# The start of a streaming-encoder kernel: squares kept in PSUM, weight units loaded before modulation weights, a moved bias copy and unread products

## Chip, cores and metric

One core of a Trainium2 chip runs the whole program once. The metric is device microseconds of that core, from the runs of the unchanged kernel: 1278.83 us is the median of three (1278.3 to 1287.64). The profile is of one further execution.

## What is computed

One layer of an encoder trunk on x (1024 positions, 1024 features), float32. The vector c gives six modulation vectors, each input goes through a root-mean-square norm, and a first projection feeds four mixers. Cut to what this case needs:

```python
cond = jax.nn.silu(c)
mod = cond @ w_ada[l] + b_ada[l]
sh1, sc1, g1, sh2, sc2, g2 = [m[:, None, :] for m in jnp.split(mod, 6, axis=-1)]
h = rms_norm(x, norm1_g[l]) * (1.0 + sc1) + sh1     # x / sqrt(mean(x*x) + eps) * g
z = h @ w_in[l]
...
x = x + g1 * (y @ w_out[l])
h = rms_norm(x, norm2_g[l]) * (1.0 + sc2) + sh2
x = x + g2 * conv_glu(h, ffn_w_up[l], conv_w, conv_b, ffn_w_down[l])
return rms_norm(x, final_g)
```

A table of relative biases, `rel_bias`, is also spread into rows at the start (the bias rows); the attention mixers use them much later.

## The kernel before

Features lie on the 128 partitions, positions along the free dimension. x is thus eight tiles of 128 x 1024 (`x_sb`), loaded in four DMAs of two. Every product of the first projection is made in three parts to keep precision: a value is split into a high half, rounded by ScalarE, and a low half, the rest. A weight unit (128 columns of the projection for all features, 512 KB, `w_raw`) is split by ScalarE (`hi`, line 745) and GpSimd (`lo`, line 576: raw minus high, both in SBUF); an x tile by ScalarE (`h_tile`, line 781, writes `h_hi`) and VectorE (`rest`, line 1263, writes `h_lo`). Only the loads of SP bring weights in: `w_raw` has two places, so load n waits until low half n - 2 is made.

The start runs so. ScalarE squares the x tiles (line 759) into a ring of two SBUF buffers, `sq_x`; VectorE adds them into `sum_x` (line 1229). TensorE sums over the partitions (`row_sums`, line 1832), ScalarE takes the root (line 764), VectorE the reciprocal (line 1235), TensorE spreads it over the partitions (`spread`, line 1839), ScalarE copies it to `rms_x` (line 770). Beside this, VectorE multiplies the modulation weights of each tile by `cond` and sums them (`ada_tile`, line 1241, two products a tile, one for shift and one for scale; `w_ada0` holds two such pairs), and two operations of one column (lines 1247 and 1248, `shift_scale`) make shift and scale from the sums. `scaled` (line 1257) multiplies x, scale and `rms_x`.

TensorE then runs `first_units`: for each x tile the products of units 0 to 3 (6 + 6 + 4 + 6 = 22 products of 512 columns), so it needs remainder k of VectorE for tile k, and, at tile 0, each unit's low half in turn.

Every engine works off its own instructions in order; that order is written out by hand, with semaphores between engines. On VectorE it is: clearing the sum, two adds, the copy of the bias rows from PSUM (line 1269), six adds; modulation pair 0; reciprocal; first product of pair 1; shift and scale 0; `scaled` 0; second product of pair 1; remainder 0; and then for each tile i: shift and scale, `scaled`, a product of pair i + 1, remainder i, the other product. On ScalarE: `cond`, eight squares, root, `hi` 0 and 1, copy of the spread, `h_tile` 0, `hi` 2 and 3, the other seven `h_tile`, `hi` 4. On GpSimd: low halves 0 to 3, then a wait for the small parameters. On SP's queue: c, x, the bias table, three small loads, modulation pairs 0 and 1, units 0 and 1, a wait for the bias rows, nine small transfers (the bias rows out, eight parameters), pair 2, unit 2, pair 3, unit 3, pairs 4 to 7, units 4 and 5. `turn_over` (line 1815) are products whose result nobody reads; they stand around the later norms.

Of the kernel before, what the change touches and what calls it, by code (L numbers as in the profile page):

```python
# [24 lines left out]
P = 128  # L25
# [52 lines left out]
def build(nc, a, out):  # L78
    with ExitStack() as ctx:
        def at(name, shape, offset):  # L80
            return nc.alloc_sbuf_tensor_at(name, shape, F32, offset=BASE + offset)
# [40 lines left out]
        win_b = at("win_b", [P, 16 + S], RB + 4160)  # L122
        h2_hi = at("h2_hi", [P, KD, HALF], RB)
        h2_lo = at("h2_lo", [P, KD, HALF], RB + 16384)
        sq_x = at("sq_x", [P, 2, S], RB)
        sum_x = at("sum_x", [P, S], RB + 8192)
        rms_x = at("rms_x", [P, S], RB + 12288)
        h_t = at("h_t", [P, 2, S], RB)
# [304 lines left out]
        def load_queries(queue, b):  # L433

            for part in range(2):
                for j in range(2):
                    queue.dma_start(q_st[q_place(b)][HD * j:HD * j + HD, part],
                                  qk_dram.ap()[part, 0:HEADS].rearrange("h d s -> d h s")[:, :, P * b:P * b + P]
                                  ).then_inc(q_loaded[b % 2], 16)

        def raw_ready(n):

            return w_loaded[n % 2], 16 * (n // 2 + 1)
# [5 lines left out]
        def _(sp):  # L449
# [11 lines left out]
            def load(n):  # L461
                if n >= 2:
                    sp.wait_ge(w_lo_ready, n - 1)
                sp.dma_start(w_raw[:, n % 2], w[n]).then_inc(w_loaded[n % 2], 16)
# [3 lines left out]
            def load_ada(i):  # L468
                if i >= 2:
                    sp.wait_ge(ada_summed, 2 * (i - 1))  # L470
                for j in range(2):
                    sp.dma_start(w_ada0[:, i % 2, j], wa[:, KD * j + i]).then_inc(ada_w_first[i], 16)

            load_ada(0)
            load_ada(1)
            load(0)
            load(1)
            sp.wait_ge(bias_row_out, 1)
            sp.dma_start(f_dram.ap(), fbias[:]).then_inc(bias_row_stored, 16)
            for name, dst in (("mix_g", mix_g), ("fin_g", fin_g), ("conv_w", conv_w), ("gm_b", gm_b),  # L480
# [1 line left out]
                sp.dma_start(dst[:], a[name]).then_inc(params_loaded, 16)  # L482
            sp.dma_start(sinks[:], a["sinks"].partition_broadcast(P)).then_inc(params_loaded, 16)
            sp.dma_start(pool_s[:], a["pool_s"].partition_broadcast(P)).then_inc(params_loaded, 16)
            load_ada(2)
            load(2)
            load_ada(3)
            load(3)
            for i in range(4, KD):
                load_ada(i)  # L490
            load(4)
# [240 lines left out]
        def _(act):  # L732
# [7 lines left out]
            def hi(n):  # L740
                rs, rv = raw_ready(n)
                act.wait_ge(rs, rv)
                if n > N_FIRST:
                    act.wait_ge(unit_done, n - 1)
                act.activation(r(w_of(n)[0]), w_raw[:, n % 2], ACT.Copy).then_inc(w_hi_ready, 1)
# [8 lines left out]
            for n in range(KD):  # L754

                act.wait_ge(x_loaded[n // 2], 16)
                if n >= 2:
                    act.wait_ge(squares_added, n - 1)
                act.activation(sq_x[:, n % 2], x_sb[:, n], ACT.Square, scale=D ** -0.5).then_inc(squares_ready, 1)

            def root(m, bank, blocks=HB):

                act.wait_ge(mean_square, m + 1)
                act.activation(root_s[:, 0:blocks], ps[:, bank, 0:blocks], ACT.Sqrt, bias=eps[:]).then_inc(root_ready, 1)

            root(0, 4, NBLK)
            hi(0)
            hi(1)
            act.wait_ge(rms_spread, 1)
            act.activation(rms_x[:], ps[:, 4:6].rearrange("p b c -> p (b c)"), ACT.Copy).then_inc(rms_kept, 1)  # L770
            def split_tiles(t0, n0, count, hi_t, bias, after):

                for g in range(count):
# [447 lines left out]
        def _(dve):  # L1221
            def vlink(ins):
                link(dve, dve_chain, ins)


            def add_squares(n0, count, ring, acc):
                for n in range(n0, n0 + count):
                    dve.wait_ge(squares_ready, n + 1)
                    dve.tensor_tensor(acc, acc, ring[:, n % 2], ALU.add).then_inc(squares_added, 1)
                    dve.wait_ge(squares_added, n + 1)  # L1230
# [29 lines left out]
            def rest(i):  # L1260
# [2 lines left out]
                dve.scalar_tensor_tensor(out=r(h_lo[:, i]), in0=h_t[:, i % 2], scalar=mod[:, i:i + 1], in1=h_hi[:, i],  # L1263
                                         op0=ALU.add, op1=ALU.subtract).then_inc(norm_lo, 1)

            vlink(dve.memset(sum_x[:], 0.0))
            add_squares(0, 2, sq_x, sum_x[:])
            dve.wait_ge(bias_row_made, 1)
            dve.tensor_scalar(fbias[:].rearrange("p (a b) -> p a b", a=3), ps[0:8, 0:3, 0:384], 1.0, None,
                              ALU.mult).then_inc(bias_row_out, 1)  # L1270
            add_squares(2, KD - 2, sq_x, sum_x[:])
            dve.wait_ge(first_params_loaded, 16 * 3)
            vlink(dve.tensor_scalar(b_scale[:], b_ada[:, KD:2 * KD], 1.0, None, ALU.add))
            dve.wait_ge(cond_ready, 1)
            ada_tile(0, 0)
            ada_tile(0, 1)
            root(0, NBLK)
            ada_tile(1, 0)
            shift_scale(0)
            dve.wait_ge(rms_kept, 1)  # L1280
            scaled(0)
            ada_tile(1, 1)
            rest(0)
            for i in range(1, KD):
                shift_scale(i)
                scaled(i)
# [518 lines left out]
        def _(pe):  # L1805
# [10 lines left out]

            def over_features(m, count, bank, sums, blocks=HB):

                if m:
                    turn_over(8)  # L1820
                row_sums(count, bank, sums, blocks)
                if m:
                    turn_over(3)
                spread(m, bank, blocks)
                if m in (1, 3):
                    turn_over(11)
# [8 lines left out]
            def spread(m, bank, blocks=HB):  # L1835
# [4 lines left out]
                                      root_r[:, t:t + 1].to_broadcast([P, P]), ident[:])  # L1840
                tr.then_inc(rms_spread, 1)

            pe.wait_ge(consts_set, 3)
            pe.wait_ge(rel_loaded, 32)
            for i in range(3):
                last = pe.matmul(ps[0:8, i, 0:384], rel[:], onehot[:, 384 * i:384 * i + 384], start=True, stop=True)
            last.then_inc(bias_row_made, 1)
            over_features(0, KD, 4, sum_x, NBLK)
            pe.wait_ge(bias_row_out, 1)

            def first_units():
# [489 lines left out]
```

## Time and profile before

| | |
|---|---|
| median of three runs | 1278.83 us |
| the profiled execution, its own time | 1279.61 us |
| its span, first to last instruction | 1277.8 us |
| TensorE products busy | 1206.6 us, 94% |
| VectorE, ScalarE, GpSimd busy | 711.7, 576.5, 628.8 us |
| first units: TensorE's last product of them | 83 us |

The profile is one execution taken by the hardware profiler. A row of the timeline is a group of like instructions: start, length in us, engine, line of the kernel, operation, what it writes from what, count, and in brackets how long the engine stood idle before and what ended that. PE is TensorE, PEld its weight loads, DVE VectorE, ACT ScalarE, POOL GpSimd, SPq the queue of SyncE that issues loads. An engine that waits shows the wait in its next row; a float32 product of TensorE shows as two instructions.

### The profile page before, as it was taken

What the parts mean: (1) busy time and instruction counts of PE and PEld (TensorE: products, weight loads), DVE (VectorE), ACT (ScalarE), POOL (GpSimd) and SP (SyncE); (2) the same over time, 40 slices, a digit from 0 to 9 for tenths busy, and PEclk for the clock granted to TensorE, in tenths of its full rate; (3) what the DMA queues carried; (4) which work ended last, traced back from release to release, by engine and by line L of the source; (5) the groups of instructions that cost most, each with busy time, mean ns of one, the idle gap of its engine ahead of it and who ended that gap; (6) DMA issues with size and microseconds to landing.
All of it is one profiled execution on the core that took longest, in us unless ns stands there. A gap on an engine that the chain in (4) does not pass through costs nothing.

```text
span 1277.8 us, 17116 instructions
## 1 busy us (share of the span) xinstructions
PE 1206.6 (94%) x5722; PEld 993.4 (78%) x5722; DVE 711.7 (56%) x1407; ACT 576.5 (45%) x993; POOL 628.8 (49%) x317
## 2 busy tenths in 40 slices
PE   2898999987899999999999999999999999999997
PEld 1676788865788788888878887888888888888876
DVE  6853878896966898989983334353521111211224
ACT  4236666554842444234423666553544234422443
POOL 1145656783414255445545566324355445544554
PEclk9999999997999999999999998999999999999999
DMA  8447663550123132232324443424222223332233
GB/s 306 161 176 258 203 182 129 169 148 17 51 83 101 55 100 92 97 116 98 99 85 150 137 141 116 136 75 152 83 96 91 94 98 98 98 99 92 92 100 143
DMA packets 58663, 153.91 MB, mean 120 GB/s; under 512 B 6600, under 2 KB 20296, under 8 KB 58608
## 3 DMA queue, kind: packets, MB, share of 16 engines
q1 hardware_dynamic: 47472, 135.12, 32.2%
q10 hardware_dynamic: 11136, 18.09, 4.5%
q8 instruction: 30, 0.49, 0.2%
q14 instruction: 25, 0.20, 0.1%
HBM read 142.66 MB, written 10.52 MB: 120 GB/s over the span
## 4 chain that ended last, share of the span: by engine, by line
PE 41%; issue 24%; POOL 15%; DVE 11%; ACT 4%; DMA 3%; POOLq 0%; ACTq 0%; SPq 0%; DVEq 0%
PE ps L1881 10%; POOL w_lo L567 10%; PE ps L1882 9%; PE ps L1884 9%; DVE unread L1351 4%; POOL act_lo L726 3%; PE ps L2172 2%; DMA w_raw<-in_w 1%; PE ps L1860 1%; PE ps L1905 1%; PE ps L1861 1%; PE ps L2161 1%; PE ps L2151 1%; DMA qi_dram<-qi_lo 1%; PE ps L1865 1%
## 5 line engine op out<-in xcount | busy, mean ns | idle before, releaser
L567 POOL TENSOR_TENSOR w_lo<-w_raw,w_hi 128x1024 fp32r<-128x1024 f32 x148 | 354.7, 2398 | 437.9 <-ACT w_hi L738 437.8
L1881 PE MATMUL ps<-h_hi,w_hi 128*128 128x512 f32 x896 | 355.1, 396 | 2.6 <-POOL w_lo L576 2.6
L1882 PE MATMUL ps<-h_lo,w_hi 128*128 128x512 f32 x896 | 350.1, 391 | 0.0
L1884 PE MATMUL ps<-h_hi,w_lo 128*128 128x512 f32 x896 | 331.4, 390 | 0.0
L738 ACT ACTIVATE w_hi<-w_raw 128x1024 fp32r<-128x1024 f32 x148 | 156.8, 1059 | 336.7 <-PE ps L1884 328.4
L1881 PEld LDWEIGHTS ps<-h_hi,w_hi 128*128 128x128 f32 x896 | 168.8, 188 | 37.9 <-POOL w_lo L576 3.4
L1884 PEld LDWEIGHTS ps<-h_hi,w_lo 128*128 128x128 f32 x896 | 168.5, 188 | 36.3
L1882 PEld LDWEIGHTS ps<-h_lo,w_hi 128*128 128x128 f32 x896 | 169.0, 189 | 32.3
L1753 DVE SCALAR_TENSOR_TENSOR ps<-conv_in,conv_w,ps 128x512 f32<-128x512 f32 x44 | 33.2, 754 | 207.7 <-ACT ps L1149 207.7
L1881 PE MATMUL ps<-act_hi,w_hi 128*128 128x512 f32 x352 | 140.8, 400 | 5.0 <-POOL act_lo L726 2.6
L1884 PE MATMUL ps<-act_hi,w_lo 128*128 128x512 f32 x352 | 137.7, 391 | 0.0
L1882 PE MATMUL ps<-act_lo,w_hi 128*128 128x512 f32 x352 | 137.7, 391 | 0.0
L1701 DVE SCALAR_TENSOR_TENSOR x<-ps,mod,x 128x512 f32<-128x512 f32 (+1 forms) x64 | 48.0, 751 | 160.3 <-PE ps L1884 160.1
L1351 DVE TENSOR_SCALAR_CACHE_REDUCE unread<-score,trial 128x640 uint8<-128x640 f32 (+1 forms) x124 | 130.6, 1077 | 2.2
L609 POOL TENSOR_TENSOR w_ada<-w_ada,cond 128x1024 f32<-128x1024 f32 x32 | 76.7, 2404 | 44.9 <-DMA w_ada<-in_w_ada 44.7
L1881 PEld LDWEIGHTS ps<-act_hi,w_hi 128*128 128x128 f32 x352 | 66.5, 189 | 20.5 <-POOL act_lo L726 5.1
L1884 PEld LDWEIGHTS ps<-act_hi,w_lo 128*128 128x128 f32 x352 | 66.4, 189 | 14.2
L1882 PEld LDWEIGHTS ps<-act_lo,w_hi 128*128 128x128 f32 x352 | 66.6, 189 | 12.5
L1334 DVE SCALAR_TENSOR_TENSOR score<-ps,wis,score 128x512 f32<-128x512 f32 (+3 forms) x70 | 46.0, 657 | 30.6 <-ACT ps L796 26.8
L726 POOL TENSOR_TENSOR act_lo<-act_f,act_hi 128x512 f32 x38 | 49.7, 1308 | 25.9 <-ACT act_hi L1161 25.7
L1156 ACT ACTIVATE conv_t<-ps 128x512 f32<-128x512 f32 x44 | 26.3, 598 | 70.7 <-DVE ps L1757 70.7
L796 ACT ACTIVATE ps<-ps 128x512 f32<-128x512 f32 (+3 forms) x80 | 38.9, 501 | 35.4 <-PE ps L1905 35.2
(255 smaller groups left out, 1842.1 us busy)
## 6 DMA issues: line engine op xcount, KB each, us to landing
w_raw<-in_w SPq DMA_DIRECT2D x173, 512.0 KB, 3.4
w_ada<-in_w_ada SPq DMA_DIRECT2D x48, 512.0 KB, 4.3
x_sb<-in_x SPq DMA_DIRECT2D x4, 1024.0 KB, 10.4
q_st<-qk_dram SPq DMA_DIRECT2D x32, 128.0 KB, 4.3
out<-fin_o ACTq DMA_DIRECT2D x16, 256.0 KB, 2.1
qi_st<-qi_dram ACTq DMA_DIRECT2D x18, 128.0 KB, 4.6
qk_dram<-qk_hi ACTq DMA_DIRECT2D x4, 512.0 KB, 2.7
qk_dram<-qk_lo ACTq DMA_DIRECT2D x4, 512.0 KB, 3.7
```

What stands on the lines that cost most here:

```text
L567: pool.tensor_tensor(r(w_lo[:, slot]), w_raw[:, slot], w_hi[:, slot], ALU.subtract).then_inc(w_lo_ready, 1)
L609: pool.tensor_tensor(t, t, cond[:], ALU.mult).then_inc(ada_weighted, 1)
L726: pool.tensor_tensor(r(act_lo[:, u + 2 * i]), act_f[:, u], act_hi[:, u + 2 * i], ALU.subtract).then_inc(act_lo_ready, 1)
L738: act.activation(r(w_hi[:, slot]), w_raw[:, slot], ACT.Copy).then_inc(w_hi_ready, 1)
L796: act.activation(ps[:, 4 + i % 4, 0:n], ps[:, 4 + i % 4, 0:n], ACT.Relu, scale=IDX_DIM ** -0.5).then_inc(relu_ready, 1)
L1334: dve.scalar_tensor_tensor(out=dst, in0=ps[:, 4 + i % 4, 0:n], scalar=wgt, in1=dst, op0=ALU.mult, op1=ALU.add).then_inc(scores_added, 1)
L1351: dve.tensor_scalar(unread[:, b % 2, 0:P * (b + 1)], sc_of(b), limit, None, op, ALU.add, accum_out=found[:, b - HB:b - HB + 1]).then_inc(k ...
L1701: dve.scalar_tensor_tensor(out=o, in0=ps[:, bank], scalar=gate, in1=o, op0=ALU.mult, op1=ALU.add).then_inc(residual_added, 1)
L1753: dve.scalar_tensor_tensor(out=ps[:, u], in0=conv_in[:, u, 1:HALF + 1], scalar=conv_w[:, w_row, 1:2], in1=ps[:, u], op0=ALU.mult, op1=ALU. ...
L1881: pe.matmul(ps[:, bank], r(hi_t[:, kk]), r(xh(kk)), start=(i == 0), stop=False)
L1882: pe.matmul(ps[:, bank], r(hi_t[:, kk]), r(xl(kk)), start=False, stop=False)
L1884: mm = pe.matmul(ps[:, bank], r(lo_t[:, kk]), r(xh(kk)), start=False, stop=last_k)
```

## The change

Five things are altered, all in the first 80 us. (1) The first square is written straight into `sum_x`, which is no longer cleared; the others go into two pairs of PSUM banks instead of SBUF. (2) The bias rows are made in PSUM banks 5 to 7 and copied out by ScalarE, after the copy of the spread, instead of by VectorE between the adds. (3) On SP's queue units 0 and 1 come ahead of all modulation weights, and pair 2, units 2 and 3 and pair 3 ahead of the bias rows and the small parameters. (4) ScalarE splits unit 0 ahead of the root; VectorE does pair 1 behind remainder 0. (5) TensorE gets 16 + 10 + 2 + 16 products of ones with ones whose results nobody reads, before and after the bias rows, before and after the spread. GpSimd's instructions are not edited.

```diff
-        sq_x = at("sq_x", [P, 2, S], RB)
+        def sq_x(n):
+            return ps[:, 2 * (n % 2):2 * (n % 2) + 2].rearrange("p b c -> p (b c)")
...
+            load(0)
+            load(1)
             load_ada(0)
             load_ada(1)
-            load(0)
-            load(1)
+            load_ada(2)
+            load(2)
+            load(3)
+            load_ada(3)
             sp.wait_ge(bias_row_out, 1)
             sp.dma_start(f_dram.ap(), fbias[:]).then_inc(bias_row_stored, 16)
...
-            load_ada(2)
-            load(2)
-            load_ada(3)
-            load(3)
             for i in range(4, KD):
                 load_ada(i)
...
-                if n >= 2:
+                if n >= 3:
                     act.wait_ge(squares_added, n - 1)
-                act.activation(sq_x[:, n % 2], x_sb[:, n], ACT.Square, scale=D ** -0.5).then_inc(squares_ready, 1)
+                act.activation(sq_x(n) if n else sum_x[:], x_sb[:, n], ACT.Square, scale=D ** -0.5).then_inc(squares_ready, 1)
...
-            root(0, 4, NBLK)
             hi(0)
+            root(0, 2, NBLK)
             hi(1)
             act.wait_ge(rms_spread, 1)
-            act.activation(rms_x[:], ps[:, 4:6].rearrange("p b c -> p (b c)"), ACT.Copy).then_inc(rms_kept, 1)
+            act.activation(rms_x[:], ps[:, 0:2].rearrange("p b c -> p (b c)"), ACT.Copy).then_inc(rms_kept, 1)
+            act.wait_ge(bias_row_made, 1)
+            act.activation(fbias[:].rearrange("p (a b) -> p a b", a=3), ps[0:8, 5:8, 0:384], ACT.Copy).then_inc(bias_row_out, 1)
...
-            vlink(dve.memset(sum_x[:], 0.0))
-            add_squares(0, 2, sq_x, sum_x[:])
-            dve.wait_ge(bias_row_made, 1)
-            dve.tensor_scalar(fbias[:].rearrange("p (a b) -> p a b", a=3), ps[0:8, 0:3, 0:384], 1.0, None,
-                              ALU.mult).then_inc(bias_row_out, 1)
-            add_squares(2, KD - 2, sq_x, sum_x[:])
+            for n in range(1, KD):
+                dve.wait_ge(squares_ready, n + 1)
+                dve.tensor_tensor(sum_x[:], sum_x[:], sq_x(n), ALU.add).then_inc(squares_added, 2 if n == 1 else 1)
+                dve.wait_ge(squares_added, n + 1)
...
             ada_tile(0, 0)
             ada_tile(0, 1)
             root(0, NBLK)
-            ada_tile(1, 0)
             shift_scale(0)
             dve.wait_ge(rms_kept, 1)
             scaled(0)
+            rest(0)
+            ada_tile(1, 0)
             ada_tile(1, 1)
-            rest(0)
...
+            def warm(count):
+
+                for _ in range(count):
+                    pe.matmul(ps[:, 4, 0:P], ones[:], ones[:], start=True, stop=True)
+
             pe.wait_ge(consts_set, 3)
+            warm(16)
             pe.wait_ge(rel_loaded, 32)
             for i in range(3):
-                last = pe.matmul(ps[0:8, i, 0:384], rel[:], onehot[:, 384 * i:384 * i + 384], start=True, stop=True)
+                last = pe.matmul(ps[0:8, 5 + i, 0:384], rel[:], onehot[:, 384 * i:384 * i + 384], start=True, stop=True)
             last.then_inc(bias_row_made, 1)
-            over_features(0, KD, 4, sum_x, NBLK)
+            warm(10)
+            row_sums(KD, 2, sum_x, NBLK)
+            warm(2)
+            spread(0, 0, NBLK)
+            warm(16)
             pe.wait_ge(bias_row_out, 1)
```

## Rows read from the trace of the kernel before

**Rows 1.** The page: the chain that ended last, by engine.
```profile
PE 41%; issue 24%; POOL 15%; DVE 11%; ACT 4%; DMA 3%; POOLq 0%; ACTq 0%; SPq 0%; DVEq 0%
```

**Rows 2.** Timeline, squares and adds: start us, us, engine line, operation [idle before].
```profile
14.14 1.35 DVE L1269 TENSOR_SCALAR fbias<-ps 8x1152 f32<-8x1152 f32 x1 [1.55 <-PE ps L1846]
15.41 7.50 DVE L1229 TENSOR_TENSOR sum_x<-sum_x,sq_x 128x1024 f32<-128x1024 f32 x6
...
16.71 1.06 ACT L759 ACTIVATE sq_x<-x_sb 128x1024 f32<-128x1024 f32 x1 [2.48 <-DVE sum_x L1229]
```

**Rows 3.** Row sums to the copy of the spread (timeline); modulation products (durations in ns).
```profile
22.97 3.57 PE L1832 MATMUL ps<-ones,sum_x 128*128 128x1 f32 x16 [8.95 <-DVE sum_x L1229]
...
26.88 0.20 DVE L1235 RECIPROCAL root_r<-root_s 128x8 f32<-128x8 f32 x1 [1.34 <-ACT root_s L764]
...
29.14 1.02 ACT L770 ACTIVATE rms_x<-ps 128x1024 f32<-128x1024 f32 x1 [0.41 <-PE ps L1839]
...
L1241 DVE SCALAR_TENSOR_TENSOR w_ada<-w_ada,cond x16: 1175/1218/1226, 23.2 to 72.4; 128x1024 f32<-128x1024 f32 x16
```

**Rows 4.** Timeline, GpSimd's low halves and the VectorE operations beside them.
```profile
27.87 4.80 POOL L576 TENSOR_TENSOR w_first<-w_raw,w_first 128x1024 fp32r<-128x1024 f32 x2 [26.82 <-ACT w_first L745]
...
28.10 2.30 DVE L1247 TENSOR_TENSOR mod<-ada,b_ada 128x1 f32<-128x1 f32 x1
...
32.72 1.28 DVE L1257 SCALAR_TENSOR_TENSOR h_t<-x_sb,scale_g,rms_x 128x1024 f32<-128x1024 f32 x1
...
36.21 1.42 POOL L576 TENSOR_TENSOR w_hi<-w_raw,w_hi 128x512 fp32r<-128x512 f32 x1 [3.54 <-ACT w_hi L745]
36.43 1.23 DVE L1247 TENSOR_TENSOR mod<-ada,b_ada 128x1 f32<-128x1 f32 x1
...
42.56 2.36 POOL L576 TENSOR_TENSOR w_lo<-w_raw,w_hi 128x1024 fp32r<-128x1024 f32 x1 [4.92 <-ACT w_hi L745]
43.56 2.45 DVE L1263 SCALAR_TENSOR_TENSOR h_lo<-h_t,mod,h_hi 128x1024 fp32r<-128x1024 f32 x1 [3.31 <-ACT h_hi L781]
```

**Rows 5.** Timeline, VectorE's last two remainders and TensorE's first product behind the units.
```profile
71.21 1.28 DVE L1263 SCALAR_TENSOR_TENSOR h_lo<-h_t,mod,h_hi 128x1024 fp32r<-128x1024 f32 x1
...
76.51 1.29 DVE L1263 SCALAR_TENSOR_TENSOR h_lo<-h_t,mod,h_hi 128x1024 fp32r<-128x1024 f32 x1 [1.22 <-ACT h_hi L781]
...
82.97 0.39 PE L1881 MATMUL ps<-h_hi,w_first 128*128 128x512 f32 x1
```

**Rows 6.** Timeline, first and last of nine small transfers, and the fourth unit's split.
```profile
15.51 0.34 SPq L479 DMA_DIRECT2D f_dram<-fbias  x1
...
20.47 1.08 SPq L484 DMA_DIRECT2D pool_s<-in_pool_s  x1
...
41.42 1.06 ACT L745 ACTIVATE w_hi<-w_raw 128x1024 fp32r<-128x1024 f32 x1 [5.29 <-DMA w_raw<-in_w]
```

**Rows 7.** Issues (timeline), their landings (DMA view, us), a PSUM-fed subtraction (ns).
```profile
4.03 0.53 SPq L453 DMA_DIRECT2D x_sb<-in_x  x1
x_sb<-in_x SPq DMA_DIRECT2D x1, 1024.0 KB, 13.4
...
8.54 3.82 SPq L472 DMA_DIRECT2D w_ada<-in_w_ada  x1
w_ada<-in_w_ada SPq DMA_DIRECT2D x1, 512.0 KB, 14.3
...
w_ada<-in_w_ada SPq DMA_DIRECT2D x1, 512.0 KB, 4.3
...
L1311 DVE TENSOR_TENSOR qi_lo<-ps,qi_hi x2: 1225/1225/1225, 80.7 to 82.0; 128x1024 fp32r<-128x1024 f32 x2
```

**Rows 8.** Timeline, TensorE behind a later wait.
```profile
113.87 0.50 PE L1881 MATMUL ps<-h_hi,w_hi 128*128 128x512 f32 x1 [2.30 <-POOL w_lo L576]
...
114.81 0.63 PE L1882 MATMUL ps<-h_lo,w_hi 128*128 128x512 f32 x1
...
117.80 0.44 PE L1882 MATMUL ps<-h_lo,w_hi 128*128 128x512 f32 x1
```

More of the change, by code:

```diff
@@ L1817, in over_features @@
             def over_features(m, count, bank, sums, blocks=HB):
-                if m:
-                    turn_over(8)
+                turn_over(8)
                 row_sums(count, bank, sums, blocks)
-                if m:
-                    turn_over(3)
+                turn_over(3)
                 spread(m, bank, blocks)
```

## The prediction
> **What bounds the kernel now.** I read the page first. The chain that ended last goes through TensorE for 41% of the span and through GpSimd for 15% [rows 1]. That is an average over the whole program. The change touches only the first norm and the four weight units behind it, so its worth has to be read there; the rest of the program can only move to the left by what this start gains. Next I read the timeline of all engines from 0 to 83 us, then the DMA landings, then the pace of the eight x tiles.
>
> The start has three parts. Until 22.9 us the squares of x are summed. VectorE copies the bias rows first and then adds six times in a row, 7.50 us from 15.41; ScalarE's fifth square waits 2.48 us for an add, so the adds set the pace and not the landing of x [rows 2]. From 22.97 on the norm is finished and the first tile is made, whose low half (its remainder, below) ends at 36.43 [rows 3, 4]; only then has TensorE something to multiply. From there VectorE makes the other seven tiles. One remainder follows another after 5.30 us, and the last ends at 76.51 + 1.29 = 77.8. TensorE ends the four units at 82.97, so the 22 products of a tile need at most 5.2 us: VectorE sets the pace [rows 5]. Hence the quantity to forecast is the end of VectorE's last remainder, 77.8 us.
>
> Where does VectorE lose time on that way? An addition of a single column takes 2.30 us and a later one 1.23 us; each ends when a subtraction on GpSimd ends (the first of two at about 30.3, the third at 37.6). From 28.10 to 32.72 VectorE does two such columns and nothing else. Beside GpSimd's fourth subtraction a remainder takes 2.45 instead of 1.28 us [rows 4, 5]. So a subtraction on GpSimd and a VectorE operation that reads two SBUF tiles do not run side by side here, and VectorE is the one held. Besides, the fourth weight unit, whose load stands behind the second pair of modulation weights on SP's queue, lands late: ScalarE stands 5.29 us for it, its tile 1 comes behind that, and VectorE waits 3.31 us for tile 1 [rows 4, 6].
>
> **The change part by part**, in the order of the changed kernel, with durations of before.
>
> Squares. The first square goes straight into the sum, PSUM takes the others in turn, and the bias copy leaves VectorE. Then x sets the end: its last load is issued at 4.03 and lands 13.4 us later, at 17.4 [rows 7]. Two squares, of which the second lies beside the first add, and two adds of 1.24 end the sum at 17.4 + 1.06 + 2 x 1.24 = 21.0 us, 1.9 before 22.9. An operation of this size that reads PSUM took 1.225 us, an add 7.50 / 6 = 1.25 [rows 2, 7], so PSUM gives and costs nothing. The clearing of the sum lay in VectorE's idle start: nothing.
>
> Weights first. Units 0 and 1 take the places on SP's queue that the modulation weights had. Behind x, loads of 512 KB land one by one; the fourth at 8.54 + 14.3 = 22.8 [rows 7], so they come (22.8 - 17.4) / 4 = 1.35 us apart and the first at 18.8. Unit 0 is then there at 18.8, the first modulation pair at 22.8. ScalarE splits unit 0 after its last square, from 19.55 to 20.6; the root's table load follows. GpSimd makes low half 0 from 20.6 to 23.0 (4.80 us for two [rows 4]). Nothing on GpSimd itself is edited; the words of the change about it can only mean this earlier start. VectorE's two modulation products of 1.175 to 1.22 us [rows 3] run from 23.0 to 25.35. They cover the row sums and the root, which before were done 3.9 us behind the sum (22.97 to 26.88 [rows 3]), now at 24.9. The reciprocal comes at 25.35, against 26.88. Were that cover gone, the row sums' own speed would count; as it is, a faster TensorE gives nothing here.
>
> Spread and first tile. From the reciprocal to the end of the copy of the spread took 29.14 + 1.02 - 26.88 = 3.3 us [rows 3], so the copy ends at 28.65. ScalarE splits unit 1 in between, from 24.95 to 26.0, and low half 1 runs on GpSimd from 26.0 to 28.4, beside a wait that VectorE has anyway. Whether its two single columns come before (25.55) or behind (28.4), the first scaling starts at about 28.7, against 32.72. From there to the end of remainder 0 it was 36.43 - 32.72 = 3.7 us [rows 4]; the modulation product that lay in it stood in a wait for ScalarE, so it stays 3.7: 32.4, which is 4.0 us earlier. The bias copy on ScalarE, bounded by a copy of 1.02 us and VectorE's 1.35 [rows 2, 3], lies in ScalarE's wait from 28.65 to 30.0.
>
> What is put back. The second modulation pair, 2.35 us, now stands behind remainder 0. So do low halves 2 and 3: load 2 is issued at 26.1, behind the third modulation pair, load 3 at 28.4, both land about 4.3 us later [rows 7], and ScalarE splits them at 31.2 and 32.7. GpSimd then holds VectorE for 1.42 + 2.4 us, less 0.1 of overlap, in a stretch where VectorE has no wait to hide it. I take all 3.7; the bounds are 0, if nothing is held, and 3.8. From the end of that pair to remainder 1 it takes 5.30 - 1.2 = 4.1 us. Remainder 1 ends at 32.4 + 2.35 + 3.7 + 4.1 = 42.55, against 43.56 + 2.45 = 46.0 [rows 4]: 3.45 us. Tiles 2 to 7 keep their 5.30.
>
> The 44 products whose results nobody reads. Each is two instructions; by the row sums' pace one takes 3.57 / 16 = 0.22 us at the lower level of the clock [rows 3], half of that at the upper. The first 16 take at most 7 us of TensorE's idle start, the next 10 at most 4.4, from 14.1 where the bias rows end to 18.5, ahead of the row sums; the two before the spread at most 0.9 of the 0.7 us that it waits. The last 16 take 3.5 to 7 us from 27.6, to 31.1 or 34.6. Unit products could start at 32.4. Even from 34.6 tile 0 is through at 39.8, before tile 1 comes at 42.55. So the higher clock buys nothing there either: TensorE is ahead of VectorE at both levels.
>
> SP's queue. Its wait for the bias rows and nine small loads, 15.51 to 21.55 = 6.0 us of issuing [rows 6], move behind the fourth modulation pair, which waits for the second pair's products, done at 38.45. So the fifth pair is issued at 45.2, not at 43.7 when its buffer is free. Its second half lands 0.4 + 4.3 us later [rows 7], at 49.9; it is wanted one and a half tiles (8.0 us) behind remainder 1, at 50.55: a margin of 0.6 us, so nothing. GpSimd's wait for the small loads lies in its idle time.
>
> Sum: 3.4 us, and all that follows hangs on results and not on a clock. The profiled execution took 1279.61 us (1.8 of it outside the span of 1277.8): 1279.61 - 3.4 = 1276.2. That execution lay 0.8 above the median of 1278.83, so against the median the forecast is 1275.4.
>
> **The rivals.** First, VectorE is not held by low halves 2 and 3. For it speaks only that neither engine is slowed while the other works elsewhere; against it, every case of [rows 4]. It gives 3.7 us more: 1271.7. TensorE, with 8 x 5.2 us from 32.4, could just follow.
>
> Second, the gain is lost further on. TensorE's products fall back from 0.39 to 0.63 us for a while behind a wait: behind 2.30 us of idle at 113.87 from 114.81 to 117.80 [rows 5, 8], 3.0 us at the lower of its two levels, of which about half is lost. Two such patches more, from another phase of the waits, would be 3.0 us: 1278.4, no change. Against it: the other phase can as well save one.
>
> Third, on the other side: GpSimd cannot get in. VectorE has no wait from remainder 0 to the last one. If low half 3 came through only after remainder 2 (47.85 + 2.4 = 50.25), TensorE would stand at unit 3 of tile 0 and need 1.4 + 7 x 5.2 = 37.8 us behind it: 88.05 against 82.97, so 1283.9. It decides from 45.2 us on (82.97 - 37.8). Against it: at 36.21 GpSimd's subtraction begins while a remainder still runs on VectorE, and it is VectorE's next operation that is held [rows 4]. Beside this mechanism stands the Trainium skill, page SBUF — State Buffer, section Who interferes with whom: the engine that issued first decides who is blocked, for the whole instruction. By that rule alone a closed VectorE stream could keep GpSimd out; the row at 36.21 shows it let in after one operation.
>
> Fourth, the fifth modulation pair is late behind the small loads. Each microsecond past 50.55 is one lost. With the 14.3 us that a landing took in the full queue it would be 59.9, so 9.4 - 3.4 = 6.0 us slower, 1284.8; but the queue is nearly empty by then, and one microsecond is the likelier size.
>
> **How the numbers follow.** Forecast 0.66, with a range of its own from 1273.5 to 1277.0 (a microsecond for the fifth pair upward, half of the held time downward); rival one 0.12; two 0.15; three 0.03; four at its full size 0.04. The predicted time is 1275.4 us. The range 1272.0 to 1279.0 leaves out most of rival one, a little of rival two, and three and four: about 0.18. A difference under 1% (12.8 us) can't be told from none in this kernel. All these cases lie inside it; for a start that goes quite otherwise I leave faster 0.02 and slower 0.03, and same 0.95.
>
> **What would show it.** In the changed profile: the last add ending near 21.0; low half 0 on GpSimd from 20.6 and the first modulation product not before 22.8; the reciprocal near 25.4; the first scaling near 28.7; remainder 0 ending near 32.4; one or two VectorE operations stretched by 1.4 and 2.4 us behind it; remainder 1 near 42.6 and the last near 74.4; ScalarE's wait of 5.29 us gone. The prediction is wrong if VectorE passes GpSimd unheld, if it waits for a modulation pair at tile 3, or if the distance from there to the end changes by more than a microsecond or two.

## The result, and the profile after

The changed kernel took 1271.59 us (median of 20 runs) beside 1277.56 us for the kernel before (20 runs). The ratio is 0.9955, 95% interval 0.9939 to 0.9972: 5.8 us less, between 3.6 and 7.8. The forecast was 3.4 us less. The profiled execution took 1271.23 us, its span 1269.5.

The chain by engine, from the page of the changed kernel, answers to [rows 1]:

```profile
PE 43%; issue 24%; POOL 15%; DVE 11%; ACT 3%; DMA 2%; ACTq 0%; POOLq 0%; SPq 0%; DVEq 0%
```

The shares stay within two points: the start is a fifteenth of the span, so its own rows have to be read. The timeline of all engines of the changed kernel, 16 to 88 us (start us, us, engine line operation, idle before and what ended it):

```profile
16.93 2.08 ACT L761 ACTIVATE ps<-x_sb 128x1024 f32<-128x1024 f32 x2 [0.47 <-DMA x_sb<-in_x]
18.06 2.48 DVE L1272 TENSOR_TENSOR sum_x<-sum_x,ps 128x1024 f32<-128x1024 f32 x2 [0.17 <-ACT ps L761]
...
20.07 2.35 POOL L578 TENSOR_TENSOR w_first<-w_raw,w_first 128x1024 fp32r<-128x1024 f32 x1 [19.02 <-ACT w_first L747]
20.57 1.88 DVE L1275 TENSOR_SCALAR b_scale<-b_ada 128x8 f32<-128x8 f32 x1
20.59 3.57 PE L1832 MATMUL ps<-ones,sum_x 128*128 128x1 f32 x16 [5.20 <-DVE sum_x L1272]
22.48 1.23 DVE L1245 SCALAR_TENSOR_TENSOR w_ada<-w_ada,cond 128x1024 f32<-128x1024 f32 x1
...
24.78 0.20 DVE L1239 RECIPROCAL root_r<-root_s 128x8 f32<-128x8 f32 x1
...
28.17 1.28 DVE L1261 SCALAR_TENSOR_TENSOR h_t<-x_sb,scale_g,rms_x 128x1024 f32<-128x1024 f32 x1 [2.99 <-ACT rms_x L772]
30.68 1.28 DVE L1267 SCALAR_TENSOR_TENSOR h_lo<-h_t,mod,h_hi 128x1024 fp32r<-128x1024 f32 x1 [1.22 <-ACT h_hi L785]
...
33.36 2.03 POOL L578 TENSOR_TENSOR w_hi<-w_raw,w_hi 128x512 fp32r<-128x512 f32 x1 [5.52 <-ACT w_hi L747]
33.46 1.06 ACT L747 ACTIVATE w_hi<-w_raw 128x1024 fp32r<-128x1024 f32 x1 [0.18 <-DMA w_raw<-in_w]
34.28 1.12 DVE L1251 TENSOR_TENSOR mod<-ada,b_ada 128x1 f32<-128x1 f32 x1
35.33 2.40 DVE L1252 SCALAR_TENSOR_TENSOR scale_g<-ada,b_scale,norm_g 128x1 f32<-128x1 f32 x1
35.35 2.36 POOL L578 TENSOR_TENSOR w_lo<-w_raw,w_hi 128x1024 fp32r<-128x1024 f32 x1
...
40.26 1.28 DVE L1267 SCALAR_TENSOR_TENSOR h_lo<-h_t,mod,h_hi 128x1024 fp32r<-128x1024 f32 x1
41.60 0.50 PE L1870 MATMUL ps<-h_hi,w_first 128*128 128x512 f32 x1 [2.19 <-DVE h_lo L1267]
42.72 6.09 SPq L474 DMA_DIRECT2D w_ada<-in_w_ada  x4
...
72.05 1.28 DVE L1267 SCALAR_TENSOR_TENSOR h_lo<-h_t,mod,h_hi 128x1024 fp32r<-128x1024 f32 x1 [1.22 <-ACT h_hi L785]
...
79.16 1.70 ACTq L869 DMA_DIRECT2D qi_dram<-qi_lo  x1
...
87.28 3.04 ACTq L821 DMA_DIRECT2D qi_st<-qi_dram  x6
```

It shows each step in its place. The sum ends at 18.06 + 2.48 = 20.54 us, the row sums lie beside work of VectorE, the reciprocal starts at 24.78 and remainder 0 ends at 31.96. ScalarE's wait of 5.29 us for the fourth unit [rows 6] is 0.18. Behind remainder 0 two columns are stretched to 1.12 and 2.40 us, and the last remainder ends at 73.33 instead of 77.80 [rows 5]: 4.47 us earlier. So much was the subject of the forecast.

The last two rows hold what was not. Behind the four units ScalarE's queue issues the last store of the index queries, and the first reload waits for that store: 87.28 - 79.16 = 8.12 us. In the kernel before (timeline, ScalarE's queue) the same distance is 93.44 - 83.63 = 9.81:

```profile
83.63 1.77 ACTq L865 DMA_DIRECT2D qi_dram<-qi_lo  x1
...
93.44 2.93 ACTq L817 DMA_DIRECT2D qi_st<-qi_dram  x6
```

There the gain grows by 1.7 us, to 6.2, which is near the 6.0 between the medians.

### The profile page after: what moved, and what is told of

It is laid out like the page before. It is cut to its first block, busy times and chain, and to the rows that moved or that the text cites. A ratio compares the mean times of both kernels' runs of the same rounds, so it can differ in the third digit from the quotient of the medians.

```text
span 1269.5 us, 17287 instructions
## 1 busy us (share of the span) xinstructions
PE 1215.7 (96%) x5810; PEld 1006.0 (79%) x5810; DVE 708.1 (56%) x1404; ACT 577.8 (46%) x994; POOL 629.0 (50%) x317
## 4 chain that ended last, share of the span: by engine, by line
PE 43%; issue 24%; POOL 15%; DVE 11%; ACT 3%; DMA 2%; ACTq 0%; POOLq 0%; SPq 0%; DVEq 0%
PE ps L1891 10%; PE ps L1892 10%; PE ps L1894 10%; POOL w_lo L569 10%; DVE unread L1353 4%; POOL act_lo L728 3%; PE ps L2182 2%; PE ps L1870 1%; DMA x_sb<-in_x 1%; PE ps L1915 1%; PE ps L1871 1%; PE ps L2171 1%; PE ps L2161 1%; PE ps L1875 1%; PE ps L1817 1%
## 5 line engine op out<-in xcount | busy, mean ns | idle before, releaser
L1891 PEld LDWEIGHTS ps<-act_hi,w_hi 128*128 128x128 f32 x352 | 66.3, 188 | 20.5 <-POOL act_lo L728 5.1
```

Of the source, the lines that this page charges most:

```text
L1891: pe.matmul(ps[:, bank], r(hi_t[:, kk]), r(xh(kk)), start=(i == 0), stop=False)
```

## The experiments

Theory I: the start gains by its own steps, and the store gains because the 44 products move TensorE's fetches of its program out of it. They are 4 instructions each (88 more matmuls and 88 more weight loads on the page: 5810 against 5722), and the fetches are single packets of 16,384 bytes, which the DMA view lists as queue q8. Rival II: the store is shorter by the other phase of x, weights and small loads. Rival III: the products help through the clock. The expectations call the forecast's own account theory V: VectorE's stream sets the end of the start, and all behind it is only moved. For the start, each part was undone alone. Each row of the table is one profile; "x lands" is the issue of the last load of x plus its time to landing in the DMA view, remainders are their ends, "store" is from its issue to the issue of the reload. Medians stand with their number of runs, ratios against the runs of the kernel before on the same chip.

| kernel | time us (runs) | ratio, 95% | x lands | sum ends | reciprocal | remainder 0 | remainder 1 | last remainder | store |
|---|---|---|---|---|---|---|---|---|---|
| before | 1277.56 (20) | 1 | 17.4 | 22.91 | 26.88 | 36.50 | 46.01 | 77.80 | 9.81 |
| before, again | 1275.12 (1) | | 16.7 | 22.24 | 26.21 | 35.83 | 45.45 | 77.26 | 9.93 |
| changed | 1271.59 (20) | 0.9939 to 0.9972 | 16.9 | 20.54 | 24.78 | 31.96 | 41.54 | 73.33 | 8.12 |
| changed, again | 1271.16 (9) | 0.9941 to 0.9973 | 16.8 | 20.43 | 24.67 | 31.85 | 41.44 | 73.24 | 7.86 |
| no products | 1272.54 (8) | 0.9943 to 0.9974 | 16.9 | 20.52 | 24.73 | 31.90 | 41.46 | 73.27 | 9.18 |
| 64 products | 1274.04 (12) | 0.9956 to 0.9999 | 18.3 | 21.88 | 26.08 | 33.27 | 42.82 | 74.62 | 9.84 |
| 22 at the start only | 1272.79 (11) | 0.9947 to 0.9975 | 16.9 | 20.51 | 24.74 | 31.92 | 41.50 | 73.27 | 7.92 |
| before + 40 products | 1274.80 (12) | 0.9966 to 1.0001 | 16.9 | 22.37 | 24.91 | 34.56 | 43.73 | 75.52 | 7.86 |
| squares in SBUF | 1271.55 (1) | | 17.1 | 20.79 | 25.36 | 32.54 | 42.14 | 73.92 | 7.92 |
| bias rows by VectorE | 1272.12 (1) | | 17.1 | 20.81 | 25.19 | 32.36 | 41.95 | 74.19 | 7.99 |
| the same, no products | 1272.63 (1) | | 16.9 | 22.36 | 26.73 | 33.90 | 43.48 | 75.44 | 9.63 |
| unit 0 behind the root | 1273.04 (10) | 0.9970 to 0.9990 | 16.8 | 20.40 | 24.58 | 33.60 | 43.17 | 74.95 | 7.93 |
| pairs ahead of units 0, 1 | 1273.38 (10) | 0.9967 to 0.9986 | 17.2 | 20.82 | 26.56 | 33.74 | 43.45 | 75.21 | 7.86 |
| pair 1 in the waits | 1270.09 (10) | 0.9925 to 0.9968 | 17.4 | 21.03 | 25.25 | 32.70 | 39.75 | 71.55 | 8.15 |
| the same, low halves on VectorE | 1267.75 (5) | 0.9903 to 0.9943 | 17.4 | 20.99 | 25.18 | 32.28 | 38.50 | 70.29 | 8.28 |

Both kernels once more, unchanged, for the scatter of these landmarks:

> The changed kernel once more, for a second profile and more runs. Theory V (VectorE's stream sets the end of the start, what follows is only moved): remainder 0 ends at 31.9, remainder 1 at 41.5, the last at 73.3 us (before: 36.4, 46.0, 77.8), within 0.3 us, and the further 1.7 us that the first profile gained at the store of the index queries (last store issued to landed 8.1 us against 9.8 before) varies from run to run. Rival D (the store is faster because of the change): the store again lands 1.5 to 2 us faster than before's 9.8.

> The kernel before once more, for a second profile. Remainder 0, 1 and the last at 36.5, 46.0 and 77.8 us (within 0.5). Theory V: the time from the last store of the index queries to the first reload, 9.8 us in the first profile of before and 7.9 to 9.2 in five profiles of changed kernels, is chance and can fall to 8 to 9 here too. Rival D (the change speeds the store): 9.5 us or more again.

A second pair gives 77.26 - 73.24 = 4.0 us for the start and 9.93 - 7.86 = 2.1 for the store. Theory V took the store's part for chance; that falls, 9.81 and 9.93 stand against 8.12 and 7.86. The start's gain is 4.0 to 4.5. The landing of x scatters by up to 0.7 us between executions of one kernel and moves all landmarks with it. Counted from that landing, the last remainder ends 60.4 and 60.5 us later in the kernel before, 56.4 twice in the changed one: 4.0 to 4.1.

**The products.** All four groups taken out:

```diff
-            warm(16)
...
-            warm(10)
             row_sums(KD, 2, sum_x, NBLK)
-            warm(2)
             spread(0, 0, NBLK)
-            warm(16)
```

> The changed kernel without its 44 unread products. Theory V: they buy nothing, as TensorE waits for VectorE at both clock levels: row sums take 3.6 us as with them, the reciprocal stays at 24.8, the last remainder ends at 73.3 +- 0.4 us, and the time is that of the changed kernel within 1 us. Rival C (the clock shares in the gain): the last remainder or TensorE's end of the first units comes 1 us or more later, and the time is 1 to 3 us above the changed kernel.

The start stays within 0.1 us at every landmark, and the store goes back to 9.18. The row sums take 3.57 us with and without the products: in the changed kernel TensorE stands idle for 5.20 us ahead of them (the row at 20.59), and the granted clock is at its lower level again (0.50 from 20.5 to 24.3 us). So the products did not speed the row sums at all. The DMA views of the 6.3 us behind the store's issue (queue: packets, MB, share of 16 engines; the issue's last number is us to landing) of the kernel before, the changed one, and the one without products:

```profile
q10 hardware_dynamic: 465, 1.72, 66.2%
q1 hardware_dynamic: 164, 0.56, 30.5%
q8 instruction: 1, 0.02, 0.9%
qi_dram<-qi_lo ACTq DMA_DIRECT2D x1, 512.0 KB, 9.8
```

```profile
q10 hardware_dynamic: 507, 1.88, 72.7%
q1 hardware_dynamic: 142, 0.49, 26.3%
issues: line engine op xcount, KB each, median us to landing
qi_dram<-qi_lo ACTq DMA_DIRECT2D x1, 512.0 KB, 8.1
```

```profile
q8 instruction: 1, 0.02, 0.9%
...
qi_dram<-qi_lo ACTq DMA_DIRECT2D x1, 512.0 KB, 9.2
```

Where a q8 packet lies in the stretch the store lands later. It comes at 86.7 us in the kernel before (3.1 behind the issue) and at 81.7 without products (2.6); in the changed kernel at 86.6, 7.4 behind the issue, when the store is all but done. The end of the long store shows what was late. The DMA view of the kernel before, 91.63 to 93.13 us, which is 8.0 to 9.5 behind the issue (busy share in 40 slices, in tenths; the store's queue):

```profile
DMA  0000200020002000200020002000200002000000
q10 hardware_dynamic: 10, 0.03, 5.4%
```

Ten packets go one after another, some 0.16 us apart, with less than one of the 16 engines busy; in the changed kernel no packet of the store is left there. So one share of the store is late when all others are done. That it is the share of the engine that made the fetch is argued; the view names no engine. If the fetch is the cause, the store must get long again when the count of products moves the fetch back, and short with any count that moves it out, wherever the products stand:

```diff
-            warm(16)
+            warm(36)
             pe.wait_ge(rel_loaded, 32)
```

> The changed kernel with 64 unread products instead of 44, the 20 more at the very start (36, 10, 2, 16). A product is four TensorE instructions, so these are 256 instructions, and TensorE's instructions are fetched in blocks of 16 KB, 256 at a time by their spacing in the traces. Theory I (the products speed the store of the index queries by moving a block's fetch out of it): with a whole block more the fetch falls where it falls without any product, near 82 us, inside the store; the time from the last store to the first reload is 9.2 to 9.8 us again, as in the four profiles without products, and the time is 1 to 2 us above the changed kernel's. Rival K (it is the clock or the products' being there): 7.9 to 8.3 us as with 44. Last remainder 73.3 +- 0.5 us by both.

```diff
-            warm(16)
+            warm(22)
             pe.wait_ge(rel_loaded, 32)
...
-            warm(10)
...
-            warm(2)
...
-            warm(16)
```

> The changed kernel with 22 unread products, all before the bias rows, none near the norm or ahead of the first units. Theory I: 88 instructions bring the block's fetch to about 71 us, ahead of the store: 7.9 to 8.3 us from the last store to the reload, and the time of the changed kernel. Rival K: without products around the norm the clock is as in the run without any, and so is the store, 9.2 us or more. Last remainder 73.3 +- 0.5 us by both.

The same views of these two, 64 products first:

```profile
q10 hardware_dynamic: 500, 1.85, 72.1%
q1 hardware_dynamic: 133, 0.47, 27.8%
q8 instruction: 1, 0.02, 1.0%
...
qi_dram<-qi_lo ACTq DMA_DIRECT2D x1, 512.0 KB, 9.8
```

```profile
q10 hardware_dynamic: 541, 2.00, 77.4%
q1 hardware_dynamic: 129, 0.45, 23.7%
...
qi_dram<-qi_lo ACTq DMA_DIRECT2D x1, 512.0 KB, 7.9
```

More products lose the gain again. The 22 at the start keep it, though the row sums then take 3.58 us at the lower level (granted clock 0.50). So rival III falls for the store. 64 x 4 = 256 instructions are one block by the Trainium skill (page Advanced Engine Details and Errata, section ISA Cache: a line of 16 KB, 256 instructions); the trace agrees, since just this count puts a fetch back into the store, as without products (at 84.2 us, 3.7 behind the issue).

The last remainder of the kernel with 64 products missed the expectation, by 1.3 us, in the squares already; counted from the landing of x it is where it was, at 56.3. A further fetch came at 15.8 us, into the loads of x (timeline of ScalarE's squares):

```profile
14.90 2.17 ACT L761 ACTIVATE ps<-x_sb 128x1024 f32<-128x1024 f32 x2 [0.59 <-DMA x_sb<-in_x]
18.27 1.97 ACT L761 ACTIVATE ps<-x_sb 128x1024 f32<-128x1024 f32 x2 [1.20 <-DMA x_sb<-in_x]
```

In the changed kernel these begin at 14.29 and 16.93. So 0.6 of the 1.3 us was there ahead of the fetch, and 0.7 came behind it; that the fetch did it rests on this one profile and is not shown.

Last, the products alone, put into the kernel before:

```diff
             last.then_inc(bias_row_made, 1)
+            warm(18)
             over_features(0, KD, 4, sum_x, NBLK)
+            warm(22)
```

> The kernel before with 40 unread products alone, 18 behind the bias rows and 22 behind the spread, where TensorE is idle; no other part of the change. Theory I: the last remainder stays at 77.3 to 77.8 us, the block's fetch comes at about 67 us instead of 87, the store takes 7.9 to 8.3 us instead of 9.8 and 9.9, and the kernel is 1 to 2 us faster than before. Rival K: the store stays at 9.8 us and the time at that of before.

The store is short here too (7.86), though x, weights and small loads are issued in their old order; and the kernel without products has them in the new order, with landmarks within 0.1 us of the changed kernel's, and a long store. So rival II falls. Over all fifteen profiles, the five with a fetch 2.6 to 4.1 us behind the store's issue show 9.2 to 9.9 us; in the ten others it comes at 7.3 or later, and they show 7.9 to 8.3. Two expectations were missed: the fetch came at 61.3 and again at 89.2 us, not near 67, and the last remainder ended at 75.52, not 77.3 to 77.8. The timeline of this kernel shows the row sums [rows 3] at the upper level:

```profile
22.43 1.95 PE L1832 MATMUL ps<-ones,sum_x 128*128 128x1 f32 x16 [2.69 <-DVE sum_x L1229]
...
24.91 0.20 DVE L1235 RECIPROCAL root_r<-root_s 128x8 f32<-128x8 f32 x1
```

Here 18 products lie right behind the bias rows, and TensorE stands idle for 2.69 us ahead of the row sums. In the kernel before nothing covers the row sums: the clock gives 3.57 - 1.95 = 1.6 us there, and 1.4 from the end of the sum to the reciprocal (2.54 against 3.97). In the changed kernel a faster row sum would have given nothing: the root is ready at 24.47, and VectorE's second modulation product ends only at the reciprocal, 24.78. The profiled execution of this kernel took 1283.0 us, 8.2 above the median: TensorE ran at the lower level for 24 us in one stretch, as the windows view shows (window, length; sum, PE, PEld, DVE, ACT, POOL busy; granted clock; DMA share and rate):

```profile
300.00:340.00 40.00, 35.20 (x205) 29.79 (x201) 27.76 (x70) 23.32 (x78) 13.58 (x17) 0.70 0.18 53
```

**Squares in PSUM, and the bias rows.**

```diff
+        sq_s = at("sq_s", [P, 2, S], RB)
...
-            return ps[:, 2 * (n % 2):2 * (n % 2) + 2].rearrange("p b c -> p (b c)")
+            return sq_s[:, n % 2]
```

> The changed kernel with the ring of squares back in SBUF, all else as changed. Theory V: nothing, the adds take 1.22 us from either memory and end with x: sum at 20.5, last remainder 73.3 us (within 0.5). Rival: GpSimd's low half 0, which begins 0.5 us before the last add ends, now holds that add or is held by it, and the last remainder moves by 0.5 to 2 us.

```diff
-            act.wait_ge(bias_row_made, 1)
-            act.activation(fbias[:].rearrange("p (a b) -> p a b", a=3), ps[0:8, 5:8, 0:384], ACT.Copy).then_inc(bias_row_out, 1)
...
+                if n == 1:
+                    dve.wait_ge(bias_row_made, 1)
+                    dve.tensor_scalar(fbias[:].rearrange("p (a b) -> p a b", a=3), ps[0:8, 5:8, 0:384], 1.0, None,
+                                      ALU.mult).then_inc(bias_row_out, 1)
```

> The changed kernel with the copy of the bias rows back on VectorE, between its first and second add; the unread products stay. Theory V as refined by the profile after: the first 16 unread products bring TensorE to the upper level, the bias rows are done at 11.6 us, the copy ends by 13.2 and the adds still wait for x: last remainder 73.3 to 73.7 us. Rival (the copy itself was the 1.9 us): the sum ends 1 us or more later, last remainder 74.5 or more.

With the same edit and the products taken out as above:

> As the run before, and without the 44 unread products. Theory V: at the lower level the bias rows end near 13.5 us, the copy at 14.9, six adds in a row of 1.24 us end at 22.4: the reciprocal comes near 26.5 and the last remainder 1.7 us after the changed kernel's, at 75.0. Rival: the adds wait for x anyway, last remainder 73.3 to 73.7.

With squares in SBUF the last remainder comes 0.6 us later. Of this 0.2 is x, which landed later, and the rest is a hold: the last add reads two SBUF tiles, low half 0 on GpSimd takes 2.69 us beside it instead of 2.35, and the scaling of 128x8 behind it 2.20 instead of 1.88. With the bias copy on VectorE and the products in place the sum ends 0.3 us later, and 0.2 of that is x again; the last remainder is 0.9 later, with a wait of 0.32 us for a modulation pair at 66.45. Without the products the sum ends 1.8 us later. The timeline without products shows it:

```profile
13.62 1.35 DVE L1274 TENSOR_SCALAR fbias<-ps 8x1152 f32<-8x1152 f32 x1 [1.78 <-PE ps L1853]
14.89 7.47 DVE L1270 TENSOR_TENSOR sum_x<-sum_x,ps 128x1024 f32<-128x1024 f32 x6
```

With products the copy starts at 12.07 and the six adds at 13.34: 7.47 us again. So an add from PSUM costs what one from SBUF does (1.245), and the 1.8 us that the sum gains come from the bias copy leaving VectorE; the products would have given most of it too, as they let the bias rows be made sooner. With the copy on ScalarE they give nothing.

**Weights first.**

```diff
-            hi(0)
             root(0, 2, NBLK)
+            hi(0)
             hi(1)
```

> The changed kernel with ScalarE's split of unit 0 back behind the root. Theory V: low halves 0 and 1 run one after the other on GpSimd from about 25.5 to 30.2 us and hold VectorE's first scaling (30.3 against 28.1); pair 0 is no longer held and ends earlier, which gains nothing as the root follows the row sums. Remainder 0 at 34.0, the last at 75.4: 2 us above the changed kernel. Rival: the first scaling is not held, last remainder 73.3.

```diff
-            load(0)
-            load(1)
             load_ada(0)
             load_ada(1)
+            load(0)
+            load(1)
```

> The changed kernel with units 0 and 1 loaded behind modulation pairs 0 and 1 again (pair 2, units 2 and 3 and pair 3 stay ahead of the small loads). Theory V: unit 0 lands near 22.8, low half 0 runs from 24.0 to 26.4 and holds the single columns, low half 1 follows to 28.7 and holds the first scaling by 0.6 us: remainder 0 at 32.6, the last at 74.0. Rival (loading the weights first is what carries the gain): the last remainder 2 us or more later than 73.3.

Each gives 1.6 to 2.0 us back at the last remainder, 1.6 to 1.8 counted from the landing of x. With the first, GpSimd has both low halves at 25.36 (4.66 us) and holds the first scaling for 1.85. With the second, ScalarE's timeline shows what I had not counted:

```profile
23.89 1.06 ACT L747 ACTIVATE w_first<-w_raw 128x1024 fp32r<-128x1024 f32 x1 [4.60 <-DMA w_raw<-in_w]
24.96 1.28 ACT L766 ACT_TABLE_LOAD   x1
26.26 0.27 ACT L766 ACTIVATE root_s<-ps,eps 128x8 f32<-128x8 f32 x1
```

The row sums, which the root needs, end at 24.46, but the root queues behind a split that waits 4.60 us for its load. The load order and the place of the split belong together: either without the other costs 1.6 to 2.0.

**The place of pair 1, and who makes the low halves.**

```diff
             shift_scale(0)
+            ada_tile(1, 0)
             dve.wait_ge(rms_kept, 1)
             scaled(0)
-            rest(0)
-            ada_tile(1, 0)
             ada_tile(1, 1)
+            rest(0)
```

> The changed kernel with modulation pair 1 put into VectorE's two waits (one product behind shift and scale 0, one before remainder 0) instead of behind remainder 0. Theory V: the first product holds GpSimd's low half 1 by about 0.8 us, so remainder 0 ends 0.5 us later (32.4), but 2.35 us need not be put back: remainder 1 at 39.7, the last at 71.5, 1.8 us below the changed kernel. Rival: the held time only moves, and the last remainder stays at 73.3 or comes later.

The same order, and the four low halves moved from GpSimd to VectorE:

```diff
-            for n in range(N_FIRST):
-                lo(n)
...
+            first_lo(0)
...
             shift_scale(0)
+            first_lo(1)
+            ada_tile(1, 0)
...
                 scaled(i)
+                if i == 1:
+                    first_lo(2)
+                    first_lo(3)
```

> The changed kernel with the low halves of units 0 to 3 made by VectorE in its waits instead of by GpSimd, and pair 1 as in the run before. Theory V (VectorE was held, 3.1 us behind remainder 0 and 1.9 us ahead of pair 0): no VectorE operation is stretched any more; four subtractions cost it 1.2 us each (0.7 the third); remainder 0 ends near 31.7, remainder 1 near 38.0, the last near 69.8; then TensorE sets the pace and ends its first units between 74 and 75.5 (78.5 in the changed kernel): 3 to 4.5 us below the changed kernel. Rival: VectorE pays for the subtractions what the holding cost, and the last remainder stays at 73 or later.

Pair 1 in VectorE's two waits brings remainder 1 forward by 1.7 to 1.8 us (2.3 counted from the landing of x, which was 0.5 later in this profile), although remainder 0 comes later: at the start, putting it behind remainder 0, as the change does, is a loss. The whole times, 1270.09 and 1271.16 us, have overlapping intervals. The hold then falls on other operations; VectorE's timeline of that kernel has a remainder of 3.35 us:

```profile
36.40 3.35 DVE L1267 SCALAR_TENSOR_TENSOR h_lo<-h_t,mod,h_hi 128x1024 fp32r<-128x1024 f32 x1
```

On VectorE itself the same halves take 0.69 and 1.23 us, and nothing is stretched:

```profile
32.20 0.15 DVE L1249 TENSOR_TENSOR mod<-ada,b_ada 128x1 f32<-128x1 f32 x1
...
33.72 0.69 DVE L1275 TENSOR_TENSOR w_hi<-w_raw,w_hi 128x512 fp32r<-128x512 f32 x1
34.93 1.23 DVE L1275 TENSOR_TENSOR w_lo<-w_raw,w_hi 128x1024 fp32r<-128x1024 f32 x1 [0.52 <-ACT w_hi L745]
...
37.22 1.28 DVE L1265 SCALAR_TENSOR_TENSOR h_lo<-h_t,mod,h_hi 128x1024 fp32r<-128x1024 f32 x1
```

This version is the fastest measured: 1267.75 us, ratio 0.9923 (0.9903 to 0.9943), 3.4 us under the changed kernel on the same chip (1271.16; the two intervals overlap by 0.0002). TensorE ends its first units at 75.5, as expected.

## Why the prediction missed

It forecast 1275.4 us and a range from 1272.0; the median is 1271.6. The difference is under 1%, as forecast, but it is 5.8 to 6.0 us and not 3.4. Of the 3.8 us between 1275.4 and 1271.6, 1.3 are the base: the forecast was taken from the median of three runs, 1278.83, and that of 20 runs is 1277.56. The other 2.5 are the change.

- **The step that failed**: "So the higher clock buys nothing there either: TensorE is ahead of VectorE at both levels", from which the sum took the 44 products at nothing, and "the rest of the program can only move to the left by what this start gains". Through the clock they buy nothing, as the kernel without them shows. But the stretch behind the start got shorter too. I priced only what the products occupy on TensorE, at two instructions each without the two weight loads, and not that 176 more instructions move every later fetch of the program. That move is worth 1.1 to 2.1 us at the store. Nothing before 83 us showed it; the store and its queues lay outside the stretch I had read.
- **The start, mis-sized by 1.0 us**: the last remainder was put at 74.4 and ended at 73.33. The terms: x landed earlier (last squares at 16.93, not 17.4), 0.46; sum to reciprocal 4.24, not 4.35, 0.11; reciprocal to remainder 0 7.18, not 7.05, -0.13 (half of it a misreading: 36.43 is the start of the next operation, remainder 0 ended at 36.50); remainder 0 to 1 9.58, not 10.15, 0.57; from there 31.79, not 31.85. Together 1.07. The 0.46 is within the scatter of executions: the kernel before, run again, has its sum 0.67 earlier. So 0.6 us are left as the error of the start, nearly all in the held time and what is put back.
- **The held time**, taken at 3.7 us, was (1.12 - 0.16) + (2.40 - 0.21) = 3.15, with the same columns unheld at 24.90 and 24.97. GpSimd's third subtraction was itself held by VectorE's product: 2.03 us, not 1.42. The bounds 0 and 3.8 held it.
- **Rival one** (not held at all) falls with that, though its 1271.7 us is what came out: the right time for a reason that isn't there.
- **Rival two** (the gain is lost to the clock further on): its two further patches are not in the first profile of the changed kernel. Such patches come and go between executions of one kernel: from 100 to 130 us the granted clock is 0.94 in the first profile of the kernel before and 1.00 in the second, and from 300 to 340 us it is 0.96 and 0.91 in the two of the changed kernel. The first of these was worth 1.4 us: the lead of the second profile grew from 0.5 us at the last remainder to 1.9.
- **Rival three** (GpSimd can't get in) falls: at 33.36 its subtraction starts while VectorE works without a gap, and VectorE's next operation, at 34.28, is held. By the Trainium skill, page SBUF — State Buffer, section Who interferes with whom, issue order decides; the trace agrees so far that GpSimd waited for the product in progress and no longer.
- **Rival four** (the fifth pair late) falls: the small transfers took 35.13 to 39.20, 4.1 us and not 6.0, so it was issued at 42.72, when its buffer was free, and not at 45.2; no remainder waits for it.
- **The squares** stand: 1.9 us forecast from before to after at the sum, 1.8 to 2.4 measured. Counted from the landing of x it is 5.5 against 3.6 us in both pairs, thus 1.9. My reason, that the bias copy and not the place of the squares is what counted, is shown by the two kernels with the copy on VectorE. **Weights first** stands as well, with 1.6 to 2.0 us for either half of it.

The whole: 4.0 to 4.5 us from the start and 1.7 to 2.1 from the store are 5.7 to 6.6; the medians say 6.0. How much of the store's part reaches the end is open. Some of it lasts past the store: at a landmark far behind it (first write of `sign`, VectorE) the two profiles of the changed kernel stand at 250.62 and 250.26 us, the one without products at 252.04. But the two of the kernel before stand there at 256.76 and 254.85, and 1.4 of these 1.9 us are one patch of the lower clock that is missing in the second: about as much as the store's part. The prediction's own sign, the distance from the last remainder to the end, says no more: it shrank by 3.8 us in the first pair (1200.0 to 1196.2) and grew by 0.3 in the second (1196.0 to 1196.3). The whole times of the kernels with and without products differ by 1.4 us with overlapping intervals, and the interval of the result, 3.6 to 7.8 us, holds the start's 4.0 alone as well. Also open is why one packet of about 1 us lengthens a transfer by up to 2.

## What to carry to other kernels

Price added instructions twice: for the time that they take on their engine, and for where they push the later fetches of its program, which a DMA view lists as a queue of its own; a transfer on the critical path is worth a look for such a packet. When GpSimd's subtraction ran beside a VectorE operation with two SBUF inputs, one of the two was held in every row shown here, so put the operation into a wait that is there anyway, or let VectorE do it in half the time. Before filling a wait with clock-raising work, ask two things: whether the clock is still up when the work behind it begins, and whether that work is uncovered. In the kernel before, with 2.69 us of idle behind the products, they gave 1.6 us at the row sums; in the changed one, with 5.20 us of idle, the row sums took 3.57 us as ever, and VectorE covered them. Before comparing landmarks of two single profiles, take off what the landing of the input differs by.

## What was not expected of the hardware

- One packet of 16,384 bytes of program, in the middle of a store of 512 KB, went with 9.2 to 9.9 us instead of 7.9 to 8.3, and the late end is a row of single packets 0.16 us apart.
- A scaling of 128x8 elements with one SBUF input was held too: 1.88 us beside GpSimd's low half (20.57), 0.17 in the kernel where VectorE makes the low halves. The page SBUF — State Buffer of the Trainium skill, in the section named above, lets such an operation contend in a two-port mode; the row agrees.
- GpSimd is held in turn by VectorE: 2.69 us instead of 2.35 beside one add, 2.03 instead of 1.42 beside a product.
- The lower level of TensorE's clock lasted 24 us in one execution at a place where eleven of the fifteen profiles show some 3 us (granted clock from 300 to 340 us: 0.70, in the others 0.83 to 0.96).
